# A hybrid attention and convolution layer on eight cores: the gate product of the attention moved to VectorE, a longer lag of the V product, and one weight loaded earlier

## The chip, the cores and the metric

The kernel runs on one Trainium2 chip, as one program on its 8 cores. The batch of 16 sequences is split into two sequences per core; the cores don't talk to each other. The metric is the device time of the slowest core in microseconds, from the start of the program to its end. Each core has TensorE (matmuls, PE in the profile), VectorE (DVE), ScalarE (ACT), GpSimd (POOL) and SyncE (SP), which here only issues DMAs.

## The reference

For each sequence of 2048 tokens and 1024 features, after a layer norm:

```python
h = x @ w_in
q, k, v, z_sb, c_val, c_gate, z_cv, g_sb, g_cv = jnp.split(h, SPLIT_POINTS, axis=-1)
# 16 heads of 64; s < t only:
# A[t,s] = sigmoid(l_ts) * prod_{s<j<t} (1 - sigmoid(l_tj)),  l_ts = q_t.k_s / 8
o_sb = _stick_breaking_attention(to_heads(q), to_heads(k), to_heads(v))
y_sb = (o_sb * jax.nn.silu(z_sb)) @ w_sb_proj
u = c_val * jax.nn.sigmoid(c_gate)
u = _causal_depthwise_conv(u, conv_w, conv_b)            # 31 taps
u = jax.nn.silu(_layer_norm(u, conv_ln_g, conv_ln_b))
y_cv = (u * jax.nn.silu(z_cv)) @ w_cv_proj
merged = jax.nn.sigmoid(g_sb) * y_sb + jax.nn.sigmoid(g_cv) * y_cv
return _layer_norm(DEEPNORM_ALPHA * x + merged @ w_out, ln_g, ln_b)
```

## The kernel before

Each core runs the same five stages for its first sequence and then for its second. A barrier of all five engines stands between stages (`barrier`, line 399: every engine drains and then waits for the other four). The stages are: input norm, transpose and V projection; attention; convolution; norm of the convolution's output with the z gate (called the norm stage here); output projections and the last norm. Every engine runs in the order in which its program is written, and waits on semaphores; no scheduler reorders anything, but a few tables, computed in Python ahead of the program, say what stands where.

**Attention.** Time is reversed along the sequence, so the products run from left to right. Two heads together are one *pair* c (8 pairs, since 128 partitions hold two heads of 64). A pair has 16 *slots*, one for each block of 128 queries; slot q (0 to 15) has (16 - q) x 128 keys, so slot 0 is the longest (2048 keys) and slot 15 the shortest (128). A slot passes through the engines like this:

1. PE computes the logits in pieces of 512 keys for both heads (line 718), into one of two PSUM tiles `lg`.
2. ACT takes the sigmoid of the negated logits (line 903) into the float32 ring `PiX`. Its space is free again when POOL has read the slot that lay there (slot n needs, for instance, the subtractions of slot 1 done for slot 3, of slot 4 for slot 7, of slot 11 for the next pair's slot 0).
3. DVE runs the cumulative product, one scan for each head (line 1056); its second operand lies in PSUM.
4. POOL subtracts neighbours, which gives the attention weights (line 578), into the bfloat16 ring `wb`. Its space is free when the transposes of an earlier slot have landed.
5. SP transposes the weights by DMA into the ring `wT` in the tile R2 (line 468). Its space is free when the V product that read it is done.
6. For two slots at a time (a *super-slot* u, 8 for each pair; u0 is slots 0 and 1, u7 slots 14 and 15), PE multiplies the transposed weights with V (line 754) into one PSUM tile. ACT copies this to one of two buffers `pvs` (line 890), and POOL multiplies it with silu(z) and stores it (line 550, the *gate product*, 128x256).

After which slot PE runs a V product is decided by `super_slots`: at least LAG_PV slots and PV_KEYS = 2400 keys behind. Counted in slots of its own pair, u0 to u7 then stand after slots 4, 6, 8, 11, 15, and after slots 1, 1 and 2 of the next pair. POOL's gate products stand one slot earlier in its own order.

`ring` places the weights in `wT`, whose capacity is WTCAP = 14336 elements for each partition. It gives each half of a super-slot (one for each head) a V product that must be done first. In the kernel before, the second half of u1 (slots 2, 3) waits for u0 at slot 4, the second half of u2 (slots 4, 5) for u1 at slot 6, the second half of u0 for the previous pair's u6 at slot 1, and both halves of u4 for u1 and u2. SP issues in order, so a held transpose holds all behind it.

Between the logits PE also computes projection tiles (128x512, 8 matmuls each, line 645): the next pair's q and k, this pair's z (all four at slot 1) and 64 tiles of the output gates (`sg` and `pg`). `slot_tiles` says behind which piece of a slot each one stands. In slot 0 of a pair there are two of them, one after piece 0 and one after piece 2 of four.

**Norm stage.** DVE subtracts the mean (line 1098), POOL multiplies by the reciprocal deviation (line 614), ACT applies silu, SP writes it to HBM and reads it back in another order, and DVE multiplies with silu(z_cv) (line 1104). PE computes the 32 z tiles of this stage into four PSUM banks, each free when ACT has read it (line 966). When the last z tile is done, hT is free, and POOL issues three weight loads of 1024 KB each (`big_load`, line 440): the second half of `w_cv_proj` and the two halves of `w_out`. Then it comes to the barrier, behind which the output stage starts.

## Time and profile before

| | |
|---|---|
| time, median of 3 runs | 2681.13 us (2676.4 to 2802.85) |
| profiled execution: time, span of its slowest core (core 1) | 2706.98 us, 2705.4 us |
| busy on core 1: PE, DVE, POOL, ACT | 2091.2, 1970.3, 1863.6, 1202.3 us |
| spans of the eight cores | 2639.5 to 2705.4 us |
| attention, first and second sequence | 144 to 870 us, 1480 to 2190 us |
| norm stage, first and second sequence | 1070 to 1199 us, 2380 to 2515 us |

The profile is one execution of core 1. The two attention stages take more than half of the span. All rows below are from this core. A row with a value in square brackets says how long the engine sat idle before the work, and which work or transfer the idle time ended with; where several semaphores were awaited, only the last one that the profile sees is named.

### The profile page before, as it was taken

What the parts mean: (1) busy time and instruction counts of PE and PEld (TensorE: products, weight loads), DVE (VectorE), ACT (ScalarE), POOL (GpSimd) and SP (SyncE); (2) the same over time, 40 slices, a digit from 0 to 9 for tenths busy, and PEclk for the clock granted to TensorE, in tenths of its full rate; (3) what the DMA queues carried; (4) which work ended last, traced back from release to release, by engine and by line L of the source; (5) the groups of instructions that cost most, each with busy time, mean ns of one, the idle gap of its engine ahead of it and who ended that gap; (6) DMA issues with size and microseconds to landing.
All of it is one profiled execution on the core that took longest, in us unless ns stands there. A gap on an engine that the chain in (4) does not pass through costs nothing.

```text
span 2705.4 us, 40345 instructions; the slowest of 8 cores (2639.5 to 2705.4 us)
## 1 busy us (share of the span) xinstructions
PE 2091.2 (77%) x11720; PEld 962.5 (36%) x11720; DVE 1970.3 (73%) x1344; ACT 1202.3 (44%) x1707; POOL 1863.6 (69%) x1385
## 2 busy tenths in 40 slices
PE   4988877767776997569939787777677769956896
PEld 4433333333333443124414333333233334422342
DVE  3748888869886553847875799898788845556488
ACT  1645555545553233422226566555555523333122
POOL 1538988878787476727754689898788837674477
PEclk9877788888887998779969888888898889978899
DMA  5538987898787353575564579787789744445653
GB/s 116 105 53 141 152 141 128 143 145 115 130 154 139 68 104 63 140 186 153 190 171 95 96 140 169 139 148 122 130 143 152 149 89 86 93 90 134 205 180 124
DMA packets 763194, 353.05 MB, mean 130 GB/s; under 512 B 679492, under 2 KB 720452, under 8 KB 762982
## 3 DMA queue, kind: packets, MB, share of 16 engines
q1 hardware_dynamic: 619750, 266.56, 45.8%
q0 software_dynamic: 124800, 50.34, 16.5%
q10 hardware_dynamic: 18432, 33.56, 4.1%
q8 instruction: 104, 1.70, 0.3%
q14 instruction: 108, 0.88, 0.1%
HBM read 190.98 MB, written 67.11 MB: 95 GB/s over the span
## 4 chain that ended last, share of the span: by engine, by line
PE 50%; DMA 15%; issue 9%; DVE 8%; SPq 6%; POOL 6%; ACT 5%; POOLq 2%; ACTq 0%; DVEq 0%
PE po L645 13%; PE lg L645 12%; DMA R<-U 8%; DVE U L1056 6%; PE po L688 5%; SPq L468 4%; PE lg L810 4%; POOL U L578 4%; DMA v_phases<-U 4%; PE po L754 4%; PE po L827 3%; PE lg L718 3%; ACT U L903 3%; PE lg L784 2%; PE po L784 2%
## 5 line engine op out<-in xcount | busy, mean ns | idle before, releaser
L1056 DVE TENSOR_TENSOR_SCAN U<-U,po 128x1536 f32<-128x1536 f32 (+15 forms) x512 | 1191.6, 2399 | 222.5 <-ACT U L903 222.3
L578 POOL TENSOR_TENSOR U<-U 128x1536 bf16<-128x1536 f32 (+15 forms) x512 | 1015.8, 1998 | 225.1 <-DVE U L1056 161.3
L903 ACT ACTIVATE U<-lg 128x1024 f32<-128x1024 f32 (+3 forms) x640 | 546.4, 901 | 79.1 <-POOL U L578 50.5
L645 PE MATMUL po<-hT,wsA 128*128 128x512 bf16 x1664 | 459.2, 432 | 5.4 <-ACT U L872 5.4
L645 PE MATMUL lg<-hT,wsA 128*128 128x512 bf16 x1408 | 337.4, 400 | 82.1 <-ACT sg L966 73.7
L754 PE MATMUL po<-R 128*64 128x256 bf16 (+1 forms) x2304 | 182.7, 316 | 212.8 <-DMA R<-U 193.0
L718 PE MATMUL lg<-U 64*128 64x512 bf16 (+3 forms) x1280 | 232.4, 384 | 132.7 <-ACT U L903 129.2
L645 PE MATMUL po<-hT,U 128*128 128x512 bf16 x1024 | 263.9, 404 | 0.0
L645 PEld LDWEIGHTS po<-hT,wsA 128*128 128x128 bf16 x1664 | 167.6, 108 | 243.0 <-issue 123.6
L645 PEld LDWEIGHTS lg<-hT,wsA 128*128 128x128 bf16 x1408 | 142.0, 102 | 274.4 <-issue 134.6
L754 PEld LDWEIGHTS po<-R 128*64 128x64 bf16 x2304 | 150.5, 129 | 241.2 <-issue 239.5
L718 PEld LDWEIGHTS lg<-U 64*128 64x128 bf16 x1280 | 63.5, 95 | 308.7 <-issue 300.0
L890 ACT ACTIVATE U<-po 128x256 f32<-128x256 f32 x128 | 49.5, 386 | 277.5 <-PE po L754 275.8
L418 POOL DMA_DIRECT2D wsA<-w_in x96 | 88.1, 919 | 121.0 <-PE lg L645 119.2
L1069 DVE TENSOR_TENSOR U<-lg,sg 128x512 bf16<-128x512 f32 x48 | 51.4, 1071 | 147.0 <-ACT sg L935 147.0
L810 PE MATMUL lg<-R 128*128 128x512 bf16 x512 | 124.0, 386 | 44.0 <-POOLq L400 44.0
L538 POOL TENSOR_TENSOR U<-U 128x1024 bf16<-128x1024 f32 x32 | 76.2, 2382 | 111.3 <-ACT U L848 111.3
L614 POOL TENSOR_TENSOR U<-U 128x512 f32<-128x512 f32 x64 | 105.0, 1654 | 58.2 <-DVE U L1098 58.1
L603 POOL TENSOR_TENSOR R<-R,U 128x512 f32<-128x512 f32 x64 | 97.6, 1525 | 62.5 <-ACT R L945 62.4
L1080 DVE TENSOR_TENSOR U<-mask,wP 128x1152 bf16<-128x1152 bf16 x64 | 123.4, 1966 | 19.3 <-PE po L784 18.5
L645 PEld LDWEIGHTS po<-hT,U 128*128 128x128 bf16 x1024 | 94.2, 102 | 118.3 <-issue 38.5
L688 PE MATMUL po<-R,hT 128*128 128x512 bf16 x512 | 129.0, 412 | 0.0
(111 smaller groups left out, 2671.5 us busy)
## 6 DMA issues: line engine op xcount, KB each, us to landing
U<-x SPq DMA_DIRECT2D x64, 512.0 KB, 7.7
U<-gates SPq DMA_DIRECT2D x64, 512.0 KB, 4.9
wsA<-w_in POOLq DMA_DIRECT2D x96, 256.0 KB, 6.8
gates<-sg ACTq DMA_DIRECT2D x64, 256.0 KB, 3.5
gates<-R ACTq DMA_DIRECT2D x64, 256.0 KB, 3.7
y<-U SPq DMA_DIRECT2D x32, 512.0 KB, 5.6
U<-w_in POOLq DMA_DIRECT2D x8, 1024.0 KB, 10.9
R<-U SPq DMA_TRANSPOSE x512, 4.0
```

Source lines behind the costliest of these rows:

```text
L468: e.dma_start(out=wT[j][:, i:i + nblk, i * 128:(i + 1) * 128], in_=wb[2 * n + hh], transpose=True).then_inc(s_wT[g % NWT][hh], 16)
L578: e.tensor_tensor(out=wb[2 * n + hh], in0=PiX[n][:, hh, 0:L], in1=PiX[n][:, hh, 1:L + 1], op=ALU.subtract).then_inc(s_sub, 1)
L614: e.tensor_tensor(out=tn[g % 6], in0=tn[g % 6], in1=rstdP, op=ALU.mult).then_inc(s_z1, 1)
L645: ins = e.matmul(out=acc, lhsT=wt[:, kc, :], rhs=rhs3[:, kc, t4 * 512:(t4 + 1) * 512], start=(kc == 0), stop=(kc == NCH - 1))
L688: ins = e.matmul(out=po[(2 * tb + half) % 4][:, :], lhsT=hT3[:, kc, tb * 128:(tb + 1) * 128], rhs=wv[half][:, kc, :], start=(kc == 0), sto ...
L718: ins = e.matmul(out=t[:, hh * 512:hh * 512 + m], lhsT=qT[cb][hs, col0:col0 + 128], rhs=kT[cb][hs, c0:c0 + m], start=True, stop=(p_ > 0))
L754: ins = e.matmul(out=pv[hh * 64:(hh + 1) * 64, 0:nq], lhsT=vrev3[:, qb + j, c * 128 + hh * 64: c * 128 + (hh + 1) * 64], rhs=wT[2 * u + hh ...
L784: ins = e.matmul(out=acc, lhsT=Wc[g % NWC][:, d * 128:(d + 1) * 128], rhs=uP[c % 2][:, g4, d:d + NTAU], start=(d == 0), stop=(d == ND - 1))
L810: ins = e.matmul(out=PP[(2 * j) % 4].rearrange("p (b t) -> p b t", b=4), lhsT=wsy[c // 4][:, kc, cc], rhs=vrev3[:, gq * 4:(gq + 1) * 4, kc ...
L903: e.activation(out=PiX[n][:, :, 1 + p_ * 512: 1 + p_ * 512 + m], in_=lg[nqk % 2][:, :].rearrange("p (h k) -> p h k", h=2)[:, :, 0:m], func ...
L1056: e.tensor_tensor_scan(out=PiX[n][:, hh, 1:L + 1], data0=PiX[n][:, hh, 1:L + 1], data1=zb, initial=1.0, op0=ALU.mult, op1=ALU.max).then_in ...
L1080: e.tensor_tensor(out=Wc[g % NWC].rearrange("p (d b n) -> p d b n", d=ND, b=NPH), in0=free_ap(mask32[:, :], 0, [[0, ND], [0, NPH], [1, 32] ...
```

## The change

Six edits, which share memory and therefore come together:

- The gate product moves from POOL to DVE. It stands after the scans of the slot at which the V product stands. Four `pvs` buffers (NPV = 4) in place of two; the two new ones lie in R2, so `wT` shrinks from 14336 to 13312 elements.
- PV_KEYS goes from 2400 to 4000. u0 to u7 now stand after slots 5, 7, 10, 14, and after slots 1, 2, 2 and 3 of the next pair.
- `ring` gives other waits with the smaller ring and the later products: the second half of u1 waits for u0 at slot 5, the second half of u2 and both halves of u3 for u1 at slot 7, both halves of u4 for u2 at slot 10, the first half of u0 for the previous pair's u4 at slot 1, its second half for the previous u5 at slot 2, and the first half of u1 for the previous u7 at slot 3.
- In slot 0 of a pair both projection tiles stand behind the last piece.
- In the norm stage the z tiles use six PSUM banks (`PZ`).
- The second half of `w_cv_proj` goes to R2 and is loaded after the third of POOL's 32 products in the norm stage; two loads are left behind the last z tile. `mTr` moves to hT.

```diff
-WTCAP = 14336
+WTCAP = 13312
+NPV = 4
 LAG_PV = 3
-PV_KEYS = 2400
+PV_KEYS = 4000
...
-                slots[n].append((P - 1 if BEHIND else min(P - 1, j * P // len(mine)),) + u)
+                slots[n].append((P - 1 if q == 0 else min(P - 1, j * P // len(mine)),) + u)
...
+        PZ = PP[0:4] + [po[2][:, :], po[3][:, :]]
...
-        pvs = [uview(94208 + i * 1024, 256, F32) for i in range(2)]
+        pvs = [uview(94208 + i * 1024, 256, F32) for i in range(2)] + \
+            [R2[:, WTCAP + 2048 + i * 512: WTCAP + 2048 + (i + 1) * 512].bitcast(F32) for i in range(2)]
...
-        wbig = [(R2[:, i * 4096:(i + 1) * 4096] if i < 3 else hT[:, (i - 3) * 4096:(i - 2) * 4096]).rearrange("p (k n) -> p k n", k=NCH)
+        wbig = [(R2[:, i * 4096:(i + 1) * 4096] if i < 4 else hT[:, (i - 4) * 4096:(i - 3) * 4096]).rearrange("p (k n) -> p k n", k=NCH)
...
-        mTr = [t[:, 12288:16384].rearrange("p (c t) -> p c t", c=NCH) for t in (hT, R2)]
+        mTr = [hT[:, 8192 + i * 4096:12288 + i * 4096].rearrange("p (c t) -> p c t", c=NCH) for i in range(2)]
...
+                    if g == 2:
+                        e.wait_ge(s_sum, 2 * s + 2)
+                        big_load(e, 3)
                     if g in (12, 16, 20, 24):
                         w_load(e, w0 + 41 + g // 4)
                 e.wait_ge(s_acc, ACC[s, "zz", 7, 3])
-                for i in range(3, 6):
+                for i in range(4, 6):
                     big_load(e, i)
...
-                    if j >= 4:
-                        bank_wait(e, (s, "zz") + PAIRS[j - 4])
-                    pe_gemm(e, (s, "zz", c, t4), PP[j % 4], wz, hT3, t4)
+                    if j >= 6:
+                        bank_wait(e, (s, "zz") + PAIRS[j - 6])
+                    pe_gemm(e, (s, "zz", c, t4), PZ[j % 6], wz, hT3, t4)
...
-                        if gu >= 2:
-                            e.wait_ge(s_gate, gu - 1)
-                        e.activation(out=pvs[u % 2], in_=pv[:, 0:256], func=AF.Copy).then_inc(s_pvc, 1)
+                        if gu >= NPV:
+                            e.wait_ge(s_gate, gu - NPV + 1)
+                        e.activation(out=pvs[u % NPV], in_=pv[:, 0:256], func=AF.Copy).then_inc(s_pvc, 1)
...
+                def dve_gate(n):
+                    for u in SUPER.get(n, []):
+                        c, qb = SLOTS[2 * u]
+                        e.wait_ge(s_pvc, s * NSUP + u + 1)
+                        e.wait_ge(s_evA, EVA[s, "z", c, qb // 4])
+                        e.tensor_tensor(out=vrev3[:, qb:qb + 2, c * 128:(c + 1) * 128],
+                                        in0=pvs[u % NPV].rearrange("p (b t) -> p b t", b=2),
+                                        in1=szT[c % 2][:, qb * 128:(qb + 2) * 128].rearrange("p (b t) -> p b t", b=2),
+                                        op=ALU.mult).then_inc(s_gate, 1)
...
                         e.tensor_tensor_scan(out=PiX[n][:, hh, 1:L + 1], data0=PiX[n][:, hh, 1:L + 1], data1=zb,
                                              initial=1.0, op0=ALU.mult, op1=ALU.max).then_inc(s_scan, 1)
+                    dve_gate(n)
```

On DVE, in slots 1 to 4 of a pair, the order before was as follows (the scans are listed as SCALAR_TENSOR_TENSOR; the last number is the slot's keys: 1920 is slot 1, 1792 slot 2, 1664 slot 3, 1536 slot 4).

```order
L1056 SCALAR_TENSOR_TENSOR U<-U,po 128x1920 [waits s_sig]
L1056 SCALAR_TENSOR_TENSOR U<-U,po 128x1920
L1056 SCALAR_TENSOR_TENSOR U<-U,po 128x1792 [waits s_sig]
L1056 SCALAR_TENSOR_TENSOR U<-U,po 128x1792
L1056 SCALAR_TENSOR_TENSOR U<-U,po 128x1664 [waits s_sig]
L1056 SCALAR_TENSOR_TENSOR U<-U,po 128x1664
```

The same place on DVE in the changed kernel, where L1045 is the gate product:

```order
L1059 SCALAR_TENSOR_TENSOR U<-U,po 128x1920
L1045 TENSOR_TENSOR R<-U 128x2x128 [waits s_pvc,s_evA]
L1059 SCALAR_TENSOR_TENSOR U<-U,po 128x1792 [waits s_sig]
L1059 SCALAR_TENSOR_TENSOR U<-U,po 128x1792
L1045 TENSOR_TENSOR R<-U 128x2x128 [waits s_pvc,s_evA]
L1045 TENSOR_TENSOR R<-R,U 128x2x128 [waits s_pvc,s_evA]
L1059 SCALAR_TENSOR_TENSOR U<-U,po 128x1664 [waits s_sig]
L1059 SCALAR_TENSOR_TENSOR U<-U,po 128x1664
L1045 TENSOR_TENSOR R<-R,U 128x2x128 [waits s_pvc,s_evA]
```

One gate product now stands after slot 1, two after slot 2 and one after slot 3; the others stand after slots 5, 7, 10 and 14.

On PE, from the last z tile of slot 1 to the first tile of slot 2, the order before was this (L645 is a projection tile, L754 the V product, L718 and L724 the logits):

```order
L645 MATMUL po<-hT,wsA 128x512 x7
L754 MATMUL po<-R 64x256 [waits s_pvc,s_wT2_0,s_wT2_1,s_wT3_0,s_wT3_1]
L754 MATMUL po<-R 64x256 x9
L754 MATMUL po<-R 64x128 x2
L754 MATMUL po<-R 64x256 [waits s_pvc,s_wT4_0,s_wT4_1,s_wT5_0,s_wT5_1]
L754 MATMUL po<-R 64x256 x5
L754 MATMUL po<-R 64x128 x2
L718 MATMUL lg<-U 128x512 [waits s_evA,s_sig]
```

And in the changed kernel, where the same three are L635, L744 and L708:

```order
L635 MATMUL po<-hT,wsA 128x512 x7
L744 MATMUL po<-R 64x256 [waits s_pvc,s_wT0_0,s_wT0_1,s_wT1_0,s_wT1_1]
L744 MATMUL po<-R 64x256 x13
L744 MATMUL po<-R 64x128 x2
L708 MATMUL lg<-U 128x512 [waits s_evA,s_sig]
```

Two V products (u5 and u6) have gone behind slot 2, and u4, which stood ahead of slot 0, has come here.

On POOL, at the end of the norm stage, the order before was:

```order
L614 TENSOR_TENSOR U<-U 128x512 [waits s_z0,s_rs6] x13
L418 DMA wsA<-w_in 128x8x128 [waits s_acc]
...
L614 TENSOR_TENSOR U<-U 128x512 [waits s_z0,s_rs6] x7
L440 DMA hT<-w_cv_proj 128x8x512 [waits s_acc]
L440 DMA hT<-w_out 128x8x512 x2
```

And in the changed kernel:

```order
L601 TENSOR_TENSOR U<-U 128x512 [waits s_z0,s_rs6] x3
L441 DMA R<-w_cv_proj 128x8x512 [waits s_sum]
L601 TENSOR_TENSOR U<-U 128x512 [waits s_z0,s_rs6] x10
...
L601 TENSOR_TENSOR U<-U 128x512 [waits s_z0,s_rs6] x7
L441 DMA hT<-w_out 128x8x512 [waits s_acc]
L441 DMA hT<-w_out 128x8x512
```

One of the three loads has moved from the end of the stage to behind its third product.

## Rows read from the trace of the kernel before

**Rows 1.** Busy time of each engine by stretch: the two attention stages

```profile
144.00:870.00 726.00, 550.58 (x3580) 251.73 (x3581) 596.07 (x257) 399.25 (x561) 574.30 (x473) 0.82 0.81 134
1480.00:2190.00 710.00, 533.08 (x3584) 247.47 (x3584) 595.58 (x256) 399.01 (x561) 573.89 (x472) 0.86 0.79 137
```

**Rows 2.** Groups by form, DVE, 144 to 870 us: busy, mean ns, idle before

```profile
L1056 DVE TENSOR_TENSOR_SCAN U<-U,po 128x2048 f32<-128x2048 f32 x16 | 69.9, 4408 | 64.2 <-ACT U L903 64.2
...
L1056 DVE TENSOR_TENSOR_SCAN U<-U,po 128x1792 f32<-128x1792 f32 x16 | 61.3, 3875 | 17.1 <-ACT U L903 17.1
...
L1056 DVE TENSOR_TENSOR_SCAN U<-U,po 128x1536 f32<-128x1536 f32 x16 | 52.8, 3342 | 7.3 <-ACT U L903 7.3
...
L1056 DVE TENSOR_TENSOR_SCAN U<-U,po 128x1152 f32<-128x1152 f32 x16 | 40.0, 2541 | 18.5 <-ACT U L903 18.5
...
L1056 DVE TENSOR_TENSOR_SCAN U<-U,po 128x512 f32<-128x512 f32 x16 | 18.6, 1205 | 10.3 <-ACT U L903 10.2
```

**Rows 3.** The same groups, DVE, 1480 to 2190 us

```profile
L1056 DVE TENSOR_TENSOR_SCAN U<-U,po 128x2048 f32<-128x2048 f32 x16 | 69.9, 4408 | 60.0 <-ACT U L903 60.0
...
L1056 DVE TENSOR_TENSOR_SCAN U<-U,po 128x1792 f32<-128x1792 f32 x16 | 61.3, 3874 | 16.4 <-ACT U L903 16.4
...
L1056 DVE TENSOR_TENSOR_SCAN U<-U,po 128x1536 f32<-128x1536 f32 x16 | 52.8, 3341 | 7.5 <-ACT U L903 7.4
...
L1056 DVE TENSOR_TENSOR_SCAN U<-U,po 128x1152 f32<-128x1152 f32 x16 | 40.0, 2541 | 16.1 <-ACT U L903 16.1
```

**Rows 4.** Waits, 144 to 870 us (the second DVE row 1480 to 2190): total, times, longest

```profile
DVE U L1056 <- ACT U L903: 119.3, 37, 25.7
DVE U L1056 <- ACT U L903: 103.0, 35, 22.2
PE po L754 <- DMA R<-U: 93.0, 21, 9.2
SPq L467 <- PE po L754: 69.0, 21, 5.3
```

**Rows 5.** Timeline, PE, V products of u1 and u4 in the fifth pair

```profile
557.18 3.09 PE L754 MATMUL po<-R 128*64 128x256 bf16 x28 [4.77 <-DMA R<-U]
...
597.36 1.81 PE L754 MATMUL po<-R 128*64 128x256 bf16 x16 [9.22 <-DMA R<-U]
```

**Rows 6.** Groups by form, ACT and POOL, 144 to 870 us

```profile
L903 ACT ACTIVATE U<-lg 128x1024 f32<-128x1024 f32 x224 | 224.4, 1027 | 38.7 <-POOL U L578 22.6 <-PE lg L724 11.7 <-PE lg L718 3.4
...
L578 POOL TENSOR_TENSOR U<-U 128x1792 bf16<-128x1792 f32 x16 | 50.7, 3172 | 6.8 <-DVE U L1056 6.0 <-issue 0.4
...
L578 POOL TENSOR_TENSOR U<-U 128x1408 bf16<-128x1408 f32 x16 | 40.2, 2533 | 4.2 <-DMA R<-U 4.2
...
L550 POOL TENSOR_TENSOR R<-U 128x256 bf16<-128x256 f32 x63 | 42.0, 668 | 13.7 <-ACT U L890 13.5
...
L578 POOL TENSOR_TENSOR U<-U 128x256 bf16<-128x256 f32 x16 | 9.4, 610 | 0.0
```

**Rows 7.** Timeline, DVE and POOL, norm stage: start us, us

```profile
1111.08 1.26 POOL L614 TENSOR_TENSOR U<-U 128x512 f32<-128x512 f32 x1 [0.75 <-DVE U L1098]
1111.23 1.96 DVE L1104 TENSOR_TENSOR U<-U,sg 128x512 bf16<-128x512 bf16 x1 [0.35 <-ACT sg L966]
1113.12 0.67 DVE L1098 TENSOR_TENSOR U<-U 128x512 f32<-128x512 f32 x1
1113.71 1.02 DVE L1104 TENSOR_TENSOR U<-U,sg 128x512 bf16<-128x512 bf16 x1
```

**Rows 8.** Timelines of PE and DVE, and the chain (second row): end of the norm stage

```profile
1150.44 25.44 PE L645 MATMUL lg<-hT,wsA 128*128 128x512 bf16 x104 [6.02 <-ACT sg L966]
...
1177.38 21.57 POOLq L400
...
1178.70 3.83 DVE L1104 TENSOR_TENSOR U<-U,sg 128x512 bf16<-128x512 bf16 x4 [5.83 <-DMA U<-v_phases]
...
2515.12 3.27 PE L810 MATMUL lg<-R 128*128 128x512 bf16 x8 [20.58 <-POOLq L400]
```

More of the change, by code:

```diff
@@ L155 @@
 SUPER = super_slots()
-GATE = {n - 1: us for n, us in SUPER.items()}
 N_END = max(SUPER) + 1
@@ L1049, in dve_prog @@
                 e.wait_ge(s_cz, s + 1)
[L1050 removed]
+                def dve_gate(n):
[7 more added lines that the diff above has]
+                                        op=ALU.mult).then_inc(s_gate, 1)
+                for n in range(N_END):
+                    if n >= NSL:
+                        dve_gate(n)
+                        continue
                     g = s * NSL + n
```

20 lines of the change are left out of this document (3 added, 17 removed).

## The prediction

> **What bounds the kernel now.** Start with the busy time by stretch. In both attention stages DVE is the busiest engine, 596 of 726 us and 596 of 710 us [rows 1]; POOL has 574 and PE 551 and 533. Nothing is full, so read next where the busiest engine stands still. The groups by form give it slot by slot, because a slot's length names it: DVE idles ahead of the 2048-key scans (slot 0), the 1792 (slot 2), 1536 (slot 4), 1152 (slot 7) and 512 (slot 12), always until the sigmoids arrive, and hardly ahead of the rest [rows 2, 3]. In the first sequence these five come to 117.4 us; 25.7 of them are the stage's start [rows 4], where nothing can run yet. In the second the four rows give 100.0 us with 22.2 of start [rows 3, 4]. So about 92 and 78 us are to be had in the two stages, and no more: the scans themselves stay.
>
> Why the sigmoids are late is in the waits of PE: 93.0 us in the first sequence go by ahead of V products whose transposes haven't landed [rows 4], and the logits of the next slot queue behind. The fifth pair shows both kinds: 4.77 us ahead of u1 (then slot 7 is late) and 9.22 us ahead of u4 (then the next slot 0 is late) [rows 5].
>
> The end of the norm stage is a second place. PE's last z tile is done at 1175.9, DVE's last product at 1182.5, but POOL's drain behind its three loads lasts until 1199 [rows 8].
>
> **Attention, part by part** (both sequences together).
>
> *Slot 0.* The idle ahead of it is 64.2 - 25.7 = 38.5 and 60.0 - 22.2 = 37.8 us [rows 2 to 4], 76.3 over 14 changes of pair. Two reasons go: u4 no longer stands ahead of it, and the two tiles no longer stand between its pieces. I keep 20 us of it, since slot 0 still needs four sigmoids of 1.03 us [rows 6] after POOL has freed the ring: -56.
>
> *Slot 2.* The tiles are moved, not removed; they and the four z tiles still stand ahead of slot 2. DVE starts slot 0 some 1.6 us earlier in each pair (four sigmoids take 4.1 us with nothing between; two tiles of 25.44/13 = 1.96 us [rows 8] between them now spread these to some 5.7), and slot 2's logits don't come earlier. So this idle grows by 1.6 us and by 0.4 us of PE's longer way, 2.0 x 16 pairs: +32. The two first pairs gain the 1.6 at the stage's start: -3.
>
> *Slots 4, 7 and 12.* Slot 4's wait is taken over by slot 2's, slot 7 no longer has u1 ahead of it, and slot 12 no longer u3: 7.3 + 18.5 + 10.3 + 7.5 + 16.1 us [rows 2, 3] and some 5 of smaller rows: -65.
>
> *The gate products themselves.* The trace has no 128x256 product on DVE. Nearest: the 128x512 products take 0.67 and 1.02 us [rows 7], and half of that is 0.34 to 0.51; I take 0.37, near the contiguous one. 128 of them are 47 us. Those after slot 1 (14) lie in slot 2's idle: +42. POOL loses 128 x 0.668 us [rows 6], which is worth nothing by itself while DVE sets the pace.
>
> *What they wait for.* This decides the sign. A gate product reads two operands from SBUF, as L1104 does; a scan reads one from there and one from PSUM. When L1104 starts with POOL free it takes 1.02 us; when it starts 0.15 us into a POOL product of 1.26 us, it takes 1.96 [rows 7]. It stood still until POOL had finished. In the attention stage POOL runs subtractions of up to 3.6 us for 0.79 of the time (574.30 of 726 us) [rows 1]. The scans behind a blocked gate product stand still too, and everything behind them. The price: after slot 2 there are two in a row. The first starts with the end of the scans and gets through, but POOL's second subtraction of slot 2 is released by the same scan and is next, so the second gate product waits its 3.17 us [rows 6]: 14 x 3.17 = 44 us. After slot 3 POOL is just behind DVE and DVE gets in first: 0. After slots 5, 7, 10 and 14 (64 in all) POOL is anywhere: half a subtraction of 0.61 to 2.53 us, mean 1.57 [rows 6], times 0.79, is 0.62 each: 40 us. Together +84. The bounds: 0, if DVE always finds a gap, and 44 + 64 x 1.57 = 144, if a subtraction has always just begun.
>
> The page "SBUF — State Buffer" of the Trainium skill, section "SBUF: two separate sides", states this as a rule against this change: a DVE instruction with two SBUF inputs and a GpSimd instruction that reads SBUF hold one shared pair of ports by an exclusive lock, for the whole instruction, and whoever comes second is blocked. By that rule the trace's 1.96 us is a full block; if the two only shared bandwidth, the 84 would be nearer to 0.
>
> *Held transposes.* SP already waited 69.0 us for V products in the first sequence [rows 4], since the ring is full. With the smaller ring and the later products the second half of u1 waits for u0 after slot 5 (before: slot 4), and the second half of u2 and all of u3 for u1 after slot 7 (before: slot 6, and u3's first half only for an earlier product). POOL writes into the space that these transposes free, so it falls behind at slots 4 to 7, and ACT needs POOL's slot 4 for slot 7. By the slots' lengths PE passes slots 5 and 7 about 7 us later than 4 and 6, of which the waits that PE no longer has for u1 (4.77 [rows 5]) give most back. Between 0 and 5 us for each pair; since slot 7 idles no more after the change and POOL has 5 us less work in a pair (8 x 0.668), most is covered: +10.
>
> Sum of the attention: -56 + 32 - 3 - 65 + 42 + 84 + 10 = +44.
>
> **Norm stage.** Six banks let PE be two tiles further when the last 13 begin, 2 x 1.96 = 3.9 us for each sequence. Behind them two loads in place of three: the drain's 21.57 us for three is 7.2 each [rows 8], and the second sequence's PE waited 20.58 us, so some 6.9. DVE's end at 1182.5 [rows 8] lies below the new end of about 1187, so it doesn't take over. Back come about 1.8 us: POOL's issue of the moved load and its transfer beside the first writes of the stage, which SP waits for. 2 x (-3.9 - 6.9 + 1.8) = -18.
>
> **The sum.** +44 - 18 = +26 us, made against the profiled execution (2706.98 us). It carries over to the median of 2681.13 unscaled: 2707. Some 2% (54 us) is what a measurement of this kernel can tell from no change.
>
> **Rivals.**
>
> *1. The gate products find their gaps.* If POOL runs close behind DVE, it is done with the slot's first subtraction when the scans end (3.17 against a scan of 3.87 us [rows 2, 6]), and DVE gets in first. For it: POOL loses 42 us of work in each sequence. Against it: two gate products stand in a row after slot 2, and between them POOL gets in. Without the 84 and the 10: 2681 - 50 - 18 = 2613.
>
> *2. Held transposes make POOL the one that sets the pace.* u1 now stands after slot 7, whose sigmoids need POOL's slot 4, which needs the transposes of slots 2 and 3 landed, of which the second half of slot 2 waits for u0 after slot 5. This ring closes through five engines. If it costs 4 us more in each pair, the time is 2707 + 16 x 4 = 2771, slower than before. It decides from about 2 us for each pair (2707 + 32 is over 2%). For it: 69.0 us of SP's waits already [rows 4], and a ring that only gets smaller; a POOL that is late also makes the gate products wait nearer to their upper bound. Against it: slots 8 to 15 are short and let POOL catch up.
>
> *3. The norm stage gives nothing.* The load that is moved delays the writes of this stage by as much as the drain saves: 2681 + 44 = 2725.
>
> **How the numbers follow.** The forecast has 0.45, with 2670 to 2750 for itself; rival 1 has 0.20, rival 2 0.27, rival 3 0.08. The time is the forecast's, 2707. The range goes from just below rival 1's value to 20 us above rival 2's, 2610 to 2790, which leaves out about 0.1 at each end. Faster by over 2% (below 2627) is rival 1 but for a little: 0.18. Slower by over 2% (above 2735) is rival 2, and the upper end of the forecast and of rival 3: 0.35. Within 2%: 0.47.
>
> **What the profile after would show.** Right, if the idle ahead of the 2048 scans falls to some 10 us beyond the start in each stage, the one ahead of 1792 rises to about 33, the one ahead of 1152 is near 0, and PE's wait of L754 for transposes is less than half. Right on what the gate products wait for, if these last 0.9 to 1.2 us in the mean, in two clusters: about 0.37, and that plus the rest of a subtraction, over 3 us for the second one after slot 2. Right on the norm stage, if POOL's drain behind two loads is about 14 us. What makes it wrong: gate products of 0.4 us in the mean (then rival 1), or a wait of DVE ahead of slots 7 to 12, and POOL's for transposes far above before (then rival 2).

## The result, and the profile after

The changed kernel took 2807.81 us in the median of six runs (2762.47 to 2925.35), the kernel before 2691.14 us in the same session. In some runs the cores of one die (0 to 3, or 4 to 7) ran at a lower clock and the time was longer, in three of the six of the changed kernel; ratios and stage times below leave such runs out. The ratio is 1.0298, 95% interval 1.0271 to 1.0326: slower by 3%. The profiled execution took 2769.61 us. Its slowest core is core 0, so the rows of after are from core 0.

Stage times below are lengths from barrier to barrier, mean of the eight cores, first and second sequence added. They are worked out from the ends of the drains in each trace. The figures of the kernel before are from the execution of [rows 1].

| stage | before | after | difference | predicted |
|---|---|---|---|---|
| attention | 1422.2 | 1516.7 | +94.5 | +44 |
| norm stage | 252.4 | 247.8 | -4.6 | -18 |
| sum of all stages | 2674.3 | 2754.6 | +80.3 | +26 |

The two attention stages by window answer to [rows 1] (stretch, length, then busy time and instructions of PE, PEld, DVE, ACT and POOL, the granted clock, the DMA share and GB/s):

```profile
133.00:905.00 772.00, 531.06 (x3528) 252.29 (x3584) 680.07 (x321) 399.46 (x562) 539.00 (x410) 0.83 0.74 126
1502.00:2256.00 754.00, 521.88 (x3527) 249.76 (x3584) 679.81 (x321) 399.88 (x562) 539.93 (x410) 0.86 0.74 129
```

DVE is busy 680 us in place of 596: the 64 gate products and what they wait for. The stretches are 46 and 44 us longer. So 84 us of DVE work came in for each sequence, and only half of them shows. The other half took idle time that was there. The groups by form on DVE, 133 to 905 us, say where (busy, mean ns, idle before); they answer to [rows 2]:

```profile
L1059 DVE TENSOR_TENSOR_SCAN U<-U,po 128x2048 f32<-128x2048 f32 x16 | 69.8, 4406 | 51.0 <-ACT U L893 51.0
...
L1059 DVE TENSOR_TENSOR_SCAN U<-U,po 128x1792 f32<-128x1792 f32 x16 | 61.3, 3875 | 17.4 <-ACT U L893 17.4
...
L1045 DVE TENSOR_TENSOR R<-U 128x256 bf16<-128x256 f32 x32 | 51.6, 1613 | 2.5 <-ACT U L880 2.5
...
L1059 DVE TENSOR_TENSOR_SCAN U<-U,po 128x1152 f32<-128x1152 f32 x16 | 39.8, 2529 | 0.9 <-ACT U L893 0.8
L1045 DVE TENSOR_TENSOR R<-R,U 128x256 bf16<-128x256 f32 x32 | 37.9, 1183 | 8.9 <-ACT R L880 8.9
```

The gate products take 1.61 and 1.18 us in the mean, 89.5 us for the sequence. The idle ahead of slot 0 is 51.0 - 20.9 (the stage's start, below) = 30.1 us, where some 10 were forecast; ahead of slot 7 (1152) it is gone, as forecast. Ahead of slot 2 (1792) it is 17.4, where about 33 were forecast; gate products now stand there, and a blocked engine counts as busy.

What the other engines wait for, same stretch (total, times, longest), beside [rows 4]:

```profile
ACT U L893 <- POOL U L566: 116.2, 28, 9.8
POOL U L566 <- DMA R<-U: 103.4, 44, 7.2
...
DVE U L1059 <- ACT U L893: 78.8, 25, 20.9
...
PE po L744 <- DMA R<-U: 59.9, 17, 6.8
```

PE's wait for transposes fell from 93.0 to 59.9 us, and not to less than half, as forecast. POOL's, 103.4 us now, was 30.8 us in the stretch of [rows 4]: the sign that the prediction had named for its second rival.

```profile
POOL U L578 <- DMA R<-U: 30.8, 17, 3.4
```

Over the whole execution, SP's wait for V products ahead of a transpose:

```profile
SPq L468 <- PE po L744: 325.0, 65, 10.0
```

SP's wait was 69.0 us in the first sequence before [rows 4] and 134.2 in the whole execution; it is 325.0 now. Read the rows as one ring: SP waits for V products, POOL for transposes (103.4), ACT for POOL (116.2), DVE for ACT. POOL's groups by form, 133 to 905 us, show at which slots it enters (before, the idle of the 1536 form was 24.6 us and that of 1920, 1280 and 1024 was 0.0):

```profile
L566 POOL TENSOR_TENSOR U<-U 128x1920 bf16<-128x1920 f32 x16 | 54.2, 3391 | 25.9 <-DMA R<-U 25.8
...
L566 POOL TENSOR_TENSOR U<-U 128x1536 bf16<-128x1536 f32 x16 | 44.0, 2754 | 40.6 <-DMA R<-U 40.6
...
L566 POOL TENSOR_TENSOR U<-U 128x1280 bf16<-128x1280 f32 x16 | 37.1, 2319 | 12.6 <-DMA R<-U 12.1 <-DVE U L1059 0.5
...
L566 POOL TENSOR_TENSOR U<-U 128x1024 bf16<-128x1024 f32 x16 | 30.2, 1892 | 13.5 <-DMA R<-U 10.9 <-DVE U L1059 2.7
```

The fourth pair shows it once. POOL, slots 1, 2 and 4 (start us, us):

```profile
444.78 3.40 POOL L566 TENSOR_TENSOR U<-U 128x1920 bf16<-128x1920 f32 x1
...
456.48 6.48 POOL L566 TENSOR_TENSOR U<-U 128x1792 bf16<-128x1792 f32 x2 [1.76 <-DMA R<-U]
...
475.67 2.74 POOL L566 TENSOR_TENSOR U<-U 128x1536 bf16<-128x1536 f32 x1 [1.24 <-DMA R<-U]
480.49 2.75 POOL L566 TENSOR_TENSOR U<-U 128x1536 bf16<-128x1536 f32 x1 [2.09 <-DMA R<-U]
```

PE's V product of u0, ACT's copy of it and ACT's first sigmoid of slot 7, then DVE:

```profile
469.03 1.88 PE L744 MATMUL po<-R 128*64 128x256 bf16 x32
```

```profile
471.07 0.38 ACT L880 ACTIVATE U<-po 128x256 f32<-128x256 f32 x1 [0.84 <-PE po L744]
...
483.39 1.03 ACT L893 ACTIVATE U<-lg 128x1024 f32<-128x1024 f32 x1 [6.87 <-POOL U L566]
```

```profile
445.06 3.41 DVE L1045 TENSOR_TENSOR R<-U 128x256 bf16<-128x256 f32 x1
...
457.57 2.36 DVE L1045 TENSOR_TENSOR R<-U 128x256 bf16<-128x256 f32 x1
459.85 3.39 DVE L1045 TENSOR_TENSOR R<-R,U 128x256 bf16<-128x256 f32 x1
```

The transpose of slot 2's second half starts at 471.0, right after u0's product (469.03 + 1.88 = 470.9), though POOL had finished this half at 462.96. POOL's slot 4 waits for space in `wb` behind it until 475.67 and 480.49, and ACT's slot 7 waits 6.87 us for POOL's end at 483.24. The DVE rows are the other mechanism. The gate product after slot 1 starts 0.28 us into POOL's subtraction (444.78 for 3.40 us) and ends 0.29 us after it; the shortest gate products take 0.39 us. The two after slot 2 stand through one of slot 2's two subtractions each, so the first doesn't get through free.

The end of the norm stage, as a chain, answers to [rows 8]:

```profile
1206.78 0.94 POOL hT L441
1207.72 15.51 POOLq L401
```

The drain behind two loads takes 15.51 us, where 21.57 were behind three.

### The profile page after: what moved, and what is told of

Its sections match the earlier page's. It is cut to its first block, busy times and chain, and to the rows that moved or that the text cites. A ratio compares the mean times of both kernels' runs of the same rounds, so it can differ in the third digit from the quotient of the medians.

```text
span 2768.1 us, 40139 instructions; the slowest of 8 cores (2734.0 to 2768.1 us)
## 1 busy us (share of the span) xinstructions
PE 2034.2 (73%) x11518; PEld 960.3 (35%) x11720; DVE 2130.6 (77%) x1472; ACT 1202.4 (43%) x1707; POOL 1791.2 (65%) x1257
## 4 chain that ended last, share of the span: by engine, by line
PE 50%; DMA 16%; SPq 9%; issue 8%; ACT 6%; POOL 5%; DVE 4%; POOLq 2%; ACTq 0%; DVEq 0%
PE po L635 15%; PE lg L635 11%; DMA R<-U 9%; SPq L469 7%; PE po L744 5%; DMA v_phases<-U 4%; PE lg L800 4%; PE po L678 4%; POOL U L566 4%; ACT U L893 4%; PE po L817 3%; PE lg L708 3%; DVE U L1059 2%; PE po L774 2%; PE lg L774 2%
## 5 line engine op out<-in xcount | busy, mean ns | idle before, releaser
L1059 DVE TENSOR_TENSOR_SCAN U<-U,po 128x1536 f32<-128x1536 f32 (+15 forms) x512 | 1196.5, 2397 | 140.6 <-ACT U L893 140.3
L566 POOL TENSOR_TENSOR U<-U 128x1536 bf16<-128x1536 f32 (+15 forms) x512 | 1025.4, 2015 | 342.6 <-DMA R<-U 196.8
L893 ACT ACTIVATE U<-lg 128x1024 f32<-128x1024 f32 (+3 forms) x640 | 545.9, 900 | 247.6 <-POOL U L566 231.3
L635 PE MATMUL po<-hT,wsA 128*128 128x512 bf16 x1767 | 449.8, 404 | 27.5 <-ACT sg L956 11.2
L708 PE MATMUL lg<-U 64*128 64x512 bf16 (+3 forms) x1280 | 239.0, 387 | 299.5 <-ACT U L893 295.5
L635 PE MATMUL lg<-hT,wsA 128*128 128x512 bf16 x1215 | 288.0, 391 | 77.5 <-ACT sg L956 66.5
L744 PE MATMUL po<-R 128*64 128x256 bf16 (+1 forms) x2304 | 186.4, 320 | 137.7 <-DMA R<-U 108.3
L635 PE MATMUL po<-hT,U 128*128 128x512 bf16 x971 | 265.8, 425 | 14.0 <-issue 9.3
L635 PEld LDWEIGHTS po<-hT,wsA 128*128 128x128 bf16 x1824 | 175.1, 103 | 247.6 <-issue 81.4
L708 PEld LDWEIGHTS lg<-U 64*128 64x128 bf16 x1280 | 64.9, 95 | 479.6 <-issue 471.7
L744 PEld LDWEIGHTS po<-R 128*64 128x64 bf16 x2304 | 153.8, 131 | 162.1 <-issue 160.7
L635 PEld LDWEIGHTS lg<-hT,wsA 128*128 128x128 bf16 x1248 | 124.4, 101 | 237.9 <-issue 103.0
L621 POOL TENSOR_TENSOR hT<-U 128x512 bf16<-128x512 f32 x64 | 107.8, 1684 | 121.9 <-DVE U L1121 112.0
L635 PEld LDWEIGHTS po<-hT,U 128*128 128x128 bf16 x1024 | 101.7, 108 | 139.7 <-issue 64.4
L817 PE MATMUL po<-hT 128*128 128x512 bf16 x494 | 116.9, 386 | 10.3 <-DVE U L1135 7.9
```

The costliest lines, as they stand in the source:

```text
L566: e.tensor_tensor(out=wb[2 * n + hh], in0=PiX[n][:, hh, 0:L], in1=PiX[n][:, hh, 1:L + 1], op=ALU.subtract).then_inc(s_sub, 1)
L635: ins = e.matmul(out=acc, lhsT=wt[:, kc, :], rhs=rhs3[:, kc, t4 * 512:(t4 + 1) * 512], start=(kc == 0), stop=(kc == NCH - 1))
L708: ins = e.matmul(out=t[:, hh * 512:hh * 512 + m], lhsT=qT[cb][hs, col0:col0 + 128], rhs=kT[cb][hs, c0:c0 + m], start=True, stop=(p_ > 0))
L744: ins = e.matmul(out=pv[hh * 64:(hh + 1) * 64, 0:nq], lhsT=vrev3[:, qb + j, c * 128 + hh * 64: c * 128 + (hh + 1) * 64], rhs=wT[2 * u + hh ...
L817: ins = e.matmul(out=po[(2 * tb + half) % 4][:, :], lhsT=mTr[tb // 4 % 2][:, kc, tb % 4 * 128:(tb % 4 + 1) * 128], rhs=wo[half][:, kc, :], ...
L893: e.activation(out=PiX[n][:, :, 1 + p_ * 512: 1 + p_ * 512 + m], in_=lg[nqk % 2][:, :].rearrange("p (h k) -> p h k", h=2)[:, :, 0:m], func ...
```

## The experiments

Every run at a glance. Times in us; ring is WTCAP; ratios are to the kernel before of the same session. Where none stands there is no interval, and the time of the profiled execution is given. Each stage time is one execution. The attention of the kernel before and of the four near-copies of it that change nothing there or only u4 (e3, e8, e12, e14) lies between 1417.5 and 1423.9 us, which shows how far such a figure can be trusted.

| run | ring, PV_KEYS, gate on | attention | norm | ratio (95%) |
|---|---|---|---|---|
| before | 14336, 2400, POOL | 1422.2 | 252.4 | 1 |
| after | 13312, 4000, DVE | 1516.7 | 247.8 | 1.0298 (1.0271 to 1.0326) |
| e1 | 14336, 2400, DVE | 1433.3 | 255.0 | 1.0021 (0.9998 to 1.0044) |
| e2 | 14336, 4000, POOL | 1501.4 | 255.0 | none; profiled 2765.64 us |
| e3 | before, norm edits | 1418.0 | 249.0 | 0.9989 (0.9953 to 1.0024) |
| e4 | 13312, 4000, DVE from PSUM | 1504.6 | 247.3 | 1.0289 (1.0250 to 1.0328) |
| e5 | 13312, 2400, DVE | 1433.3 | 248.0 | 1.0022 (1.0007 to 1.0038) |
| e6 | 16384, 4000, POOL | 1412.2 | 254.8 | 0.9966 (0.9953 to 0.9980) |
| e7 | 16384, 2400, POOL | 1412.3 | 255.1 | 0.9982 (0.9963 to 1.0002) |
| e8 | before, u4 later | 1423.3 | 252.6 | 1.0007 (0.9985 to 1.0029) |
| e9 | before, u1 later | 1442.5 | 252.9 | 1.0087 (1.0064 to 1.0110) |
| e10 | before, u0 later | 1460.8 | 254.5 | 1.0136 (1.0107 to 1.0164) |
| e11 | 15360, 2400, POOL | 1396.1 | 254.6 | none; profiled 2659.62 us |
| e12 | e3, load at step 24 | 1417.5 | 248.5 | 0.9995 (0.9978 to 1.0013) |
| e13 | 15360, 4000, POOL | 1386.9 | 255.1 | 0.9862 (0.9828 to 0.9895) |
| e14 | before, six banks alone | 1423.9 | 247.6 | 0.9968 (0.9948 to 0.9988) |
| e15 | e11, norm edits | 1394.8 | 249.8 | 0.9905 (0.9873 to 0.9938) |
| e16 | 15360, 4000, DVE | 1473.3 | 248.6 | 1.0167 (1.0134 to 1.0200) |
| e17 | 15360, 4000, DVE from PSUM | 1400.4 | 248.7 | none; profiled 2662.18 us |
| e18 | e13, six banks | 1385.8 | 248.0 | 0.9856 (0.9832 to 0.9880) |

Two theories stood against each other at the start: the gate product's block on DVE (the prediction's +84), and the held transposes (its +10 and its second rival).

**e1: the gate product on DVE, nothing else.**

```diff
-                def pool_gate(n):
...
-                    pool_gate(n)
...
+                def dve_gate(n):
...
+                    dve_gate(n)
```

> The kernel before with one edit: the gate product on VectorE, after the scans of the slot at which its V product stands (PV_KEYS stays 2400, two buffers, ring of 14336). Theory 1, the block: a gate product with two SBUF operands stands still until GpSimd's subtraction is done. In the changed kernel its mean was 1.40 us, 179 us in all, where an unblocked one took 0.39. Then this kernel is 30 to 80 us slower than before, its gate products last over 1 us in the mean, and SyncE waits for V products no longer than before (about 134 us). Theory 2, the held transposes: the loss comes from the later V products and the smaller ring, neither of which is here. Then this kernel is within 15 us of before.

Attention +11.1 us. The gate products (page of the profile):

```profile
L1041 DVE TENSOR_TENSOR R<-U 128x256 bf16<-128x256 f32 x128 | 130.7, 1030 | 27.2 <-ACT U L876 27.2
```

They take 130.7 us of DVE, but the scans' idle falls from 222.5 to 98.2 us. Most of the block is paid from idle time.

**e2: PV_KEYS alone.**

```diff
-PV_KEYS = 2400
+PV_KEYS = 4000
```

> The kernel before with one edit: PV_KEYS 4000 in place of 2400 (gate product on GpSimd, ring of 14336, two buffers). Theory 1, the block: nothing of it is here; PE's waits for transposes (193 us before) fall to some 110, and the kernel is 20 to 60 us faster. Theory 2, the held transposes: SyncE waits for V products well over 200 us (before 134, changed kernel 325), GpSimd falls behind, and the kernel is 30 to 60 us slower.

Attention +79.2 us: nearly the whole loss, without any gate product on DVE. The groups of the page:

```profile
L578 POOL TENSOR_TENSOR U<-U 128x1536 bf16<-128x1536 f32 (+15 forms) x512 | 1015.4, 1999 | 310.8 <-DMA R<-U 208.0 <-DVE U L1056 101.9 <-PE po L645 0.6
...
L754 PE MATMUL po<-R 128*64 128x256 bf16 (+1 forms) x2304 | 192.0, 326 | 129.9 <-DMA R<-U 100.8 <-ACT U L890 15.5 <-issue 13.7
```

PE's wait fell from 193.0 to 100.8 us, as the later products should make it; POOL's wait for transposes rose from 61.5 to 208.0. The idle time ahead of the scans shows where this lands (mean of eight cores, both sequences, without the stages' starts). Ahead of slots 7 and 12 it falls, from 26.9 to 18.3 and from 12.5 to 0; but ahead of slot 0 it rises from 73.6 to 116.7, of slot 3 from 0.4 to 28.8 and of slot 8 from 0 to 23.6 us.

**e3: the norm edits alone** (six banks, the moved load).

```diff
+                    if g == 2:
+                        e.wait_ge(s_sum, 2 * s + 2)
+                        big_load(e, 3)
```

> The kernel before with the norm stage's edits alone: six banks for the z tiles, the second half of w_cv_proj in R2 and loaded after the third product, two loads at the end. By the prediction 18 us faster. By the two traces: the drain is 5.6 and 2.2 us shorter, but the last z tile comes 7 us later after the stage's start, so 0 to 6 us faster. If the gain is over 12 us, the lateness of the z tiles was not the moved load's doing.

Too little to be measured by the ratio; the norm stages give 3 us. More at e12 and e14.

**e4: the changed kernel with the block taken away.** The second operand comes from a column of zeros in PSUM, added; the multiplication by silu(z) is left out.

```diff
-                                        in1=szT[c % 2][:, qb * 128:(qb + 2) * 128].rearrange("p (b t) -> p b t", b=2),
-                                        op=ALU.mult).then_inc(s_gate, 1)
+                                        in1=bass.AP(tensor=czero.tensor, offset=czero.offset, ap=[list(czero.ap[0]), [0, 2], [0, 128]]),
+                                        op=ALU.add).then_inc(s_gate, 1)
```

> The changed kernel, with the gate product's second operand a zero column in PSUM, added, in place of silu(z) in SBUF: same instruction count, place, shape and waits, but one SBUF operand, as the scans have. It leaves the multiplication by silu(z) out. Theory 1, the block: the gate products last 0.4 us all alike, DVE wins back 128 x 1.0 us where nothing else waits, and the kernel is 40 to 90 us faster than the changed one (about before's time or below). Theory 2, the held transposes: the gate products get short too, but GpSimd is late for the transposes as before, DVE's saved time turns into idle time ahead of the scans, and the kernel stays within 25 us of the changed one.

The two forms of the gate product fall to 0.40 us:

```profile
L1045 DVE TENSOR_TENSOR R<-R,po 128x256 bf16<-128x256 f32 x64 | 25.8, 403 | 24.3 <-ACT R L880 24.2
L1045 DVE TENSOR_TENSOR R<-U,po 128x256 bf16<-128x256 f32 x64 | 25.4, 397 | 13.2 <-ACT U L880 13.2
```

That frees 179.3 - 51.2 = 128 us of DVE time, and attention gives back 12 us. The scans' idle rises from 140.6 to 234.3 us. In the changed kernel the block is real, and it costs little, since DVE would stand idle anyway.

**e5: the changed kernel at PV_KEYS 2400.**

```diff
-PV_KEYS = 4000
+PV_KEYS = 2400
```

> The changed kernel with PV_KEYS 2400 in place of 4000; ring of 13312, gate product on VectorE, slot 0's tile behind its pieces, and the norm edits all stay. Theory (held transposes, brought about by the late V products): nearly the whole loss goes; the two attention stages together (mean of eight cores) fall from 1516.7 us to 1415 to 1440, ratio to the kernel before 0.99 to 1.01, POOL's idle ahead of its subtractions for transposes back from 196.8 to under 90 us. Rival A (the smaller ring of 13312 is enough to hold them at any place of the V products): attention stays above 1480, ratio above 1.02. Rival B (the moved tile of slot 0 costs, by the wait ahead of slot 2): 1450 to 1480 with the sub idle small and the idle ahead of the 1792-key scans still about 33 us.

83 of the 94.5 us are gone. Attention is e1's to the tenth: the smaller ring, the two more buffers and the moved tile together cost nothing at 2400.

**e6 and e7: a ring of 16384**, at 4000 and at 2400. Its space comes from two of the four buffers for the output gates' sigmoids.

```diff
-NSP = 4
+NSP = 2
-WTCAP = 14336
+WTCAP = 16384
```

> The kernel before with PV_KEYS 4000 and a ring of transposes of 16384 in place of 14336 columns; the space comes from two of the four buffers of the background sigmoids (NSP 2). With it the first transposes of slot 0 are held by nothing, those of slot 4's second half by u0 in place of u1, and those of slot 8's second half by u1 in place of u2; slot 2's second half still waits for u0 after slot 5. Theory (held transposes): a good part of the 79 us that PV_KEYS 4000 alone cost in the attention stages (1422.2 to 1501.4) goes: 1435 to 1475 us. If the ring isn't the cause and the V products just close the pair too late on PE and ACT, it stays at 1490 or more. Against a control with the same ring and buffers at 2400, sent with it.

> Control: the kernel before (PV_KEYS 2400) with the ring of 16384 and two background buffers. Theory (held transposes): the 69 us that SP waited in the first sequence for V products shrink to under 40, POOL's and so DVE's idle by a few us; attention 1405 to 1422 us, ratio 0.99 to 1.00. If two buffers for the background sigmoids hold ACT up, it is above 1430, and this is to be taken off the run with 4000.

With this ring the late products cost nothing in the sum (1412.2 against 1412.3), though slot 2's second half still waits for u0 in six of the eight pairs. So it isn't their lateness, but what they hold. A good part of the 79 us was expected back in e6, and all of it came.

**e8, e9, e10: one V product of each pair later**, in the kernel before with its own ring. `super_slots` computes the slots 4, 6, 8, 11, 15, 17, 17, 18 for u0 to u7 (16 and more are the next pair's); a table takes its place. This is e8; e9 has 7 for u1 and e10 has 5 for u0, each with 15 for u4.

```diff
-        n = max(2 * u + 1 + LAG_PV, last)
...
-        at.setdefault(n, []).append(u)
...
+    late = (4, 6, 8, 11, 17, 17, 17, 18)
...
+        at.setdefault(16 * (u // 8) + late[u % 8], []).append(u)
```

> The kernel before, with only one V product of each pair moved: u4 from the next pair's slot 0 (slot 16) to slot 17; u0 to u3 stay after slots 4, 6, 8 and 11. The first half of slot 0's transposes waits for nothing later than before, so no transpose is held longer except those behind u4 itself in the ring. Theory: the early V products (u0 after 5, u1 after 7) carry the loss, and u4's move takes its part of the idle ahead of the 2048-key scans away: attention 1395 to 1420 us against 1422, ratio 0.98 to 1.00. If u4's move alone brings the loss: above 1460 us.

> The kernel before with one V product of each pair moved: u1 after slot 7 in place of 6; its ring of 14336 stays. The transposes of the second halves of slots 4 and 6 and of the first half of slot 8 then wait for u1 after slot 7. Theory (held transposes): this alone brings a part of the 79 us of PV_KEYS 4000, 20 to 45 us in the attention stages (1442 to 1467), ratio 1.005 to 1.018. If the loss hangs on u0 alone, it stays at 1415 to 1430 and u1's own wait on PE just goes.

> The kernel before with one V product of each pair moved: u0 after slot 5 in place of 4. The transposes of the second half of slot 2 and the first of slot 4 then wait for u0 after slot 5. Theory (held transposes): 30 to 60 us in the attention stages (1452 to 1482), the larger part, since these are long slots and nothing is behind POOL yet that could give it time; ratio 1.01 to 1.022. If it is below 1430 as u1's run too, then neither hold counts alone, and only both together close the ring.

u4 costs nothing (+1.1), u1 20.3 us, u0 38.6 us; u0 and u1 together 59 of e2's 79.2. The rest isn't told apart. It may be u2 and u3, or the holds together. u1's part lies in the second sequence alone (first 711.1 us against 719.1 before, second 731.4 against 703.0); why isn't shown.

A gain was expected of u4, and none came. The idle ahead of slot 0 fell from 73.6 to 50.2 us, that ahead of slot 2 rose from 31.2 to 79.1 (mean of eight cores, both sequences).

**e11 and e13: a ring of 15360** with three buffers for the output gates, at 2400 and at 4000. In this ring slot 2's second half no longer waits for u0 in the first, third, fifth and seventh pair. In the second, fourth, sixth and eighth it still does, which both expectations below overlook.

```diff
-NSP = 4
+NSP = 3
-WTCAP = 14336
+WTCAP = 15360
```

> The kernel before (PV_KEYS 2400) with a ring of 15360 and three buffers for the background sigmoids. In this ring the second half of slot 2 waits for the pair before alone, no more for u0 after slot 4, and slot 4's for u0 in place of u1. Theory: less is held than with 14336, and ACT waits less for its stores than with two buffers (90.8 to 100.6 us idle there); attention 1395 to 1412 us against 1422.2 and 1412.3 (ring of 16384, two buffers), ratio 0.99 to 0.998. If the store waits are covered anyway, as 16384: 1412.

> The kernel before with PV_KEYS 4000, a ring of 15360 and three buffers for the background sigmoids. No transpose of slot 2 is held by u0 in this ring; slot 4's wait for u0 after slot 5, slot 6's and 8's for u1 after 7. Theory (held transposes): attention within 12 us of the 1396.1 of the same ring at 2400: 1390 to 1410; whether below or above tells if the late products gain by themselves. If the late products cost of themselves and the ring only hid it, over 1430.

1396.1 and 1386.9 us. POOL's wait for transposes in e11, whole execution:

```profile
POOL U L578 <- DMA R<-U: 31.3, 18, 3.6
```

The ring, with one store buffer less, is worth 26 us in the kernel before already, and in this ring the late V products *gain* 9 us (e18 against e15 says the same, with the norm stage changed in both). The pairs show why it is no more. From the start of a pair's first scan to that of the next pair's (mean of eight cores, both sequences), e13 takes 79.6 us in the first, third, fifth and seventh pair, and 85.8 in the second, fourth and sixth, where u0 still holds slot 2's second half. In e11 the two kinds take 83.3 and 83.2 us; without the fifth pair, which is long in the kernel before too (92.8 us), the first kind takes 78.9 us in e13 and 81.1 in e11. So within one execution the same late products gain where this hold is absent and lose 2.6 us for each pair where it stands. The two kinds differ in two more holds, of slots 0 and 8, but those end earlier in the kind that loses.

**e12 and e14: the norm stage apart.** e12 is e3 with the load at step 24; e14 has the six banks alone.

```diff
+                    if g == 24:
+                        e.wait_ge(s_sum, 2 * s + 2)
+                        big_load(e, 3)
```

> The kernel before with the norm edits, but the moved load issued at step 24 of the norm stage in place of step 2. If the transfer beside the stage's first writes took back what the shorter drain gives, the norm stages (both, mean of eight cores) fall from 249.0 us (load at step 2) to 238 to 244; before had 252.4. If the end is set by POOL's steps or VectorE's products and not by the drain, it stays at 247 to 251.

> The kernel before with six banks for the z tiles in the norm stage (the two last banks of the set in place of two more turns of the first four) and nothing else: the loads stay as they were, three behind the last z tile. If the six banks make the last z tile late, ScalarE's last Silu comes at 112 to 115 us of the stage (before 107.8) and the two stages last 256 to 268 us. If the moved load does it, ScalarE's last Silu stays at 106 to 108 and the stages last 245 to 252 (before and its like: 254 in the mean).

The ten kernels without norm edits have 254.2 us in the mean (252.4 to 255.1), the eight with both edits 248.5 (247.3 to 249.8), and the two with the banks alone 247.6 and 248.0 (e14, e18). The banks give all of it. Mean over cores and sequences, each norm stage from its start: POOL's first load behind the last z tile comes at 105.9 us before, 102.0 in e14, 108.1 in e3 and e12; from there to the stage's end it is 20.2, 21.7, 16.4 and 16.1 us. The moved load shortens the end by 5.3 us and makes the z tiles 6.1 us later. That it is the load is seen from when they fall behind: in e3 (load at 16.2 us) ScalarE's first z tile ends 7.0 us later than in e14, while in e12 (load at 69.6 us) the first 14 tiles come within 0.4 us of e14's, and from the 20th on they are some 6 us late. Core 0, the first norm stage, the wait of ACT for the writes to HBM, first e14, then e3:

```profile
ACT U L959 <- DMA v_phases<-U: 35.0, 16, 6.6
```

```profile
ACT U L962 <- DMA v_phases<-U: 42.5, 20, 6.1
```

**e16 and e17: the changed kernel with the ring of 15360**, and the same with the gate product's operand from PSUM as in e4 (multiplication by silu(z) left out).

```diff
-WTCAP = 13312
-NPV = 4
+WTCAP = 15360
+NPV = 2
```

> The changed kernel with its ring at 15360 in place of 13312 (three buffers for the background sigmoids, two of the V products' results in place of four); the late V products, the gate product on VectorE, the moved tile and the norm edits all stay. Theory (held transposes): of the 94.5 us that the change costs in attention at least 75 go; 1400 to 1440, ratio 0.990 to 1.005. The gate product's own 11 us stay. If the gate on VectorE is a second cause that only shows with late products, over 1450.

> The changed kernel with the ring of 15360, and in the gate product the second operand replaced by a column of zeros in PSUM, added: the multiplication by silu(z) is left out. In the ring of 13312 this took nothing off (1516.7 to 1504.6 us of attention). If the gate product's block (225 us for 128 products, mean 1768 ns, against about 400 ns with the PSUM operand) is what keeps the changed kernel at 1473 us once no transposes are held, attention falls by 60 to 95 us to 1380 to 1410, ratio 0.98 to 0.995. If the moved tile of slot 0 is the cause, it stays above 1450.

At least 75 us were expected back in e16, and 43 came: POOL's wait for transposes fell from 196.8 to 49.9 us, and something else now sets the pace. e16 is 86 us above e13, and the gate products take more than in any other run:

```profile
L1044 DVE TENSOR_TENSOR R<-U 128x256 bf16<-128x256 f32 x128 | 225.1, 1768 | 17.2 <-ACT U L879 17.2
```

```profile
L1044 DVE TENSOR_TENSOR R<-U,po 128x256 bf16<-128x256 f32 x128 | 49.7, 397 | 22.3 <-ACT U L879 22.3
```

The second row is e17. The block is gone, 175 us of DVE time back, and attention falls by 72.9 us. In e16 the scans idle 59.1 us, in the changed kernel 140.6. With the ring of 15360 DVE sets the pace, and its block is worth 73 us; with the ring of 13312 the same block was worth 12. The remaining 13.5 us between e17 and e13 are the products' own 50 us of DVE, the moved tile and the smaller change of buffers, not told apart.

**e15 and e18: the versions that the runs point to.** e15 is e11 with the norm edits, e18 is e13 with the six banks alone.

> The version that the runs point to: the kernel before with a ring of 15360, three buffers for the background sigmoids, PV_KEYS 2400, gate product on GpSimd as before, and the norm edits. Theory: 1396 (attention) and 248 (norm, as with the norm edits in five runs): ratio to the kernel before 0.985 to 0.992, some 2650 us. It would fall short if the norm gain doesn't add: 0.990 to 0.994.

> The kernel before with a ring of 15360, three buffers for the background sigmoids, PV_KEYS 4000, gate product on GpSimd, slot 0's tile between its pieces, and of the norm edits the six banks alone. Theory: 1387 (attention) and 248 (norm): ratio to the kernel before 0.980 to 0.988, some 2635 us.

e15 has 0.9905 (0.9873 to 0.9938) and e18 0.9856 (0.9832 to 0.9880), both within what was expected. e18's median of four runs is 2643.49 us: 1.4% faster than the kernel before, a gain clear of the noise but under 2%, and the gate product stays on GpSimd.

## Why the prediction was wrong

It forecast 2707 us, +26; the ratio makes it some +80 (0.0298 x 2681.13), which is 2761 us. The mechanism of its second rival happened: held transposes make POOL late. That this rival's time, 2771 us, is so near is in part luck. It kept the forecast's other terms of attention, -92 us for the rearrangement (-56 + 32 - 3 - 65) and +126 for the gate products (42 + 84). By the runs these are -9 (e13 against e11, the late products; the tile adds 0 in e5) and +11 (e1).

*Held transposes* is the step that failed. The holds were named right (the second half of u1 on u0, of u2 on u1, POOL late at slots 4 to 7, ACT's slot 7 on POOL's slot 4), and bounded by 0 to 5 us for each pair. The prediction took +10 in all, since "slot 7 idles no more after the change and POOL has 5 us less work in a pair, most is covered". The late products cost 79.2 us in all, 5.0 for each pair (e2), and that is net of what they gain: with e13's 9 us of gain added back, the holds cost some 88 us or 5.5 for each pair, above the bound (an estimate, since e13 has another ring). The cover wasn't there. In e4 POOL has the same less work as in the changed kernel, and it waits 228.8 us for transposes; in e2, where it keeps the gate products, it waits 208.0. SP's 69.0 us [rows 4] said that the ring was what ran out; a ring of 15360 gave 26 us even to the kernel before (e11).

*What the gate products wait for* was right as a mechanism, too small as DVE time, and wrong as a term of this sum. Forecast were 84 us and an upper bound of 144; measured are 179.3 - 51.2 = 128 us in the changed kernel and 175 in e16. Time above 0.4 us for each product, by place, mean of the eight cores of the changed kernel, says what was left out: 33 us for those after slot 1, which had no term of their own; 11 for the first and 35 for the second after slot 2 (forecast 0 and 44); 0 after slot 3, as forecast; 44 for the rest (forecast 40). As wall time this is 12 us in the changed kernel (e4) and 73 us where DVE sets the pace (e17). The two limits don't add: the held transposes alone make attention 1501 us (e2), the block with a larger ring 1473 (e16), and both together 1517.

*The gate products themselves*: forecast 0.37 us each, measured 0.40 (e17).

*The rearrangement* is read here as the time between scans, mean of the eight cores, both sequences, in two comparisons. The moved tile, together with the smaller ring and four buffers (e5 against e1): slot 0 from 53.0 to 24.2 us, slot 2 from 51.3 to 83.4. The +32 forecast for slot 2 is exact, and it takes back what slot 0 gains. The late products (e13 against e11): slot 0 from 70.1 to 59.9, slot 2 from 31.8 to 21.8, slot 4 from 9.8 to -0.1, slot 7 from 12.5 to 3.8; but slot 3 from -2.6 to 14.5 and slot 8 from -2.7 to 9.4 (below zero, two scans overlap in the record). So the idle time went at slots 4 and 7, and much of it came back at the slots that follow 2 and 7. Attention gained 9 us, where -65 and a part of the -56 had been put down to the late products. This is the second term that failed.

*Norm stage*: forecast -18, measured -4.6, and some -6 against the mean of the kernels without these edits. PE's 3.9 us from six banks is exact (105.9 to 102.0). The shorter drain gave 5.3 us and not 6.9; behind two loads it is 15.51 us long, where about 14 was forecast. "Back come about 1.8 us" was 6.1: the writes that ACT waits for land later beside the moved load, at step 24 as at step 2. For this edit the third rival's mechanism holds; only the banks gave something.

*The sum* shows how a wrong step can hide. Read as DVE's time [rows 1], idle fell by 78 us in the two stretches (forecast -56 + 32 - 3 - 65 + 10 = -82), and busy time grew by 168 (forecast 42 + 84 = 126). So it seems that only the gate product was mis-sized. e4 refutes that: with 128 us of the busy time taken out, attention falls by 12. By experiments, one edit at a time, the sum is +79 (e2), +11 (e1) and 0 for tile and ring at 2400 (e5 against e1): +90 of the +94.5.

Of the block, the page "SBUF — State Buffer" of the Trainium skill says in its section "SBUF: two separate sides" that whoever starts first, a DVE instruction with two SBUF inputs or a GpSimd instruction that reads SBUF, holds the shared ports for the whole instruction. The traces agree: 0.40 us in the mean with an operand in PSUM, and 3.41 us in the fourth pair with both in SBUF.

## What to carry to other kernels

Before a consumer is moved later, ask what its buffer holds. V products one to three slots later freed PE of 92 us of waits and gave POOL 147 us more of them, since the ring had no space for what they held (e2 against before, slowest cores). If a trace already shows the producer waiting for the ring, enlarge the ring first. Here 1024 elements, taken from one of four store buffers, gave 26 us by themselves (e11), and turned the late products from a loss of 79 us (e2) into a gain of 9 (e13).

And don't simply add the prices of two limits on one pace. Here the larger alone was 79 us (e2), the other 73 where it set the pace (e17), and both together 94.5. Price each alone, then ask what is left when one is removed, as e4 and e17 did with the same edit (12 and 73 us).
